# Expert routing of a decoder step: scatter, index and combine work moved between loop steps, branch order swapped

**Trace summary.** The page is one execution under the profiler, slowest core; times in us unless marked ns, Lnnn a source line. Parts: engine busy times, 40 slices in busy tenths (PEclk is TensorE's granted clock), DMA queues, the critical chain, the costliest instruction groups (busy, mean ns, idle before and its releaser), DMA issues.

```text
span 1615.2 us, 29889 instructions
## 1 busy us (share of the span) xinstructions
PE 1559.0 (97%) x12340; PEld 1387.8 (86%) x12340; DVE 934.3 (58%) x1278; ACT 741.6 (46%) x1135; POOL 268.1 (17%) x342
## 2 busy tenths in 40 slices
PE   8999999999999999999999989899999999999988
PEld 7999998999999999899999877577777777776878
DVE  4577645443244434555776376577677777776364
ACT  5232544222122224452325467566666666566352
POOL 6665401000000000306651002000000000002010
PEclk9999999999999999999999989999999999999999
DMA  5365541223122321324663508778777787778212
GB/s 197 105 145 142 166 158 66 91 96 108 71 92 91 106 93 64 124 79 121 133 149 105 183 1 308 277 274 291 265 284 281 269 297 266 283 263 331 85 48 92
DMA packets 78236, 266.39 MB, mean 165 GB/s; under 512 B 10832, under 2 KB 11352, under 8 KB 78096
## 3 DMA queue, kind: packets, MB, share of 16 engines
q1 hardware_dynamic: 63072, 219.51, 40.2%
q0 software_dynamic: 15040, 45.13, 8.8%
HBM read 243.48 MB, written 21.35 MB: 164 GB/s over the span
## 4 chain that ended last, share of the span: by engine, by line
PE 81%; issue 6%; DVE 5%; ACT 3%; DMA 2%; POOL 1%; POOLq 0%; ACTq 0%; DVEq 0%; SPq 0%
PE lin L809 65%; PE aux L809 13%; DVE zreg L2068 1%; DMA xslot<-htok,idxu 1%; DVE zreg L2071 1%; DVE h_lo L2071 1%; PE aux L1268 1%; ACT dw L1502 1%; PE aux L1157 1%; ACT h_hi L1502 1%; DVE x L2068 1%; DMA zreg<-xslot 0%; DMA wreg<-in_w_in_slabs 0%; POOL xslot L768 0%; PE aux L1159 0%
## 5 line engine op out<-in xcount | busy, mean ns | idle before, releaser
L809 PE MATMUL lin<-h_hi,whi 128*128 128x260 f32 x1616 | 427.9, 286 | 10.7 <-DVE zreg L2068 7.3
L809 PE MATMUL lin<-h_lo,whi 128*128 128x260 f32 x1616 | 421.5, 283 | 0.0
L809 PE MATMUL lin<-h_hi,wlo 128*128 128x260 f32 x1616 | 326.3, 283 | 0.0
L809 PEld LDWEIGHTS lin<-h_hi,whi 128*128 128x128 f32 x1616 | 305.7, 189 | 15.2 <-DVE wlo L2068 10.4
L809 PEld LDWEIGHTS lin<-h_lo,whi 128*128 128x128 f32 x1616 | 305.3, 189 | 0.5 <-issue 0.5
L2068 DVE TENSOR_TENSOR dw<-wreg,dw 128x1024 fp32r<-128x1024 f32 (+1 forms) x184 | 214.7, 1176 | 86.7 <-ACT dw L1502 82.1
L809 PEld LDWEIGHTS lin<-h_hi,wlo 128*128 128x128 f32 x1616 | 249.5, 189 | 0.0
L1502 ACT ACTIVATE dw<-wreg 128x1024 fp32r<-128x1024 f32 (+1 forms) x184 | 186.8, 1023 | 113.8 <-PE lin L809 106.4
L2068 DVE TENSOR_TENSOR wlo<-wreg,whi 128x1024 fp32r<-128x1024 f32 (+1 forms) x140 | 184.2, 1317 | 73.5 <-ACT whi L1502 73.5
L809 PE MATMUL lin<-dw,xg_hi 128*128 128x512 f32 (+1 forms) x768 | 208.2, 381 | 1.4 <-DVE dw L2068 1.4
L1502 ACT ACTIVATE whi<-wreg 128x1024 fp32r<-128x1024 f32 (+1 forms) x140 | 151.5, 1086 | 82.2 <-DMA wreg<-in_w_in_slabs 28.0
(11 more groups left out here) (374 smaller groups left out, 2539.3 us busy)
## 6 DMA issues: line engine op xcount, KB each, us to landing
wreg<-in_moe_gate_up_wide SPq DMA_DIRECT2D x96, 512.0 KB, 6.1
wreg<-in_moe_w_down SPq DMA_DIRECT2D x56, 512.0 KB, 5.6
wreg<-in_w_in_slabs SPq DMA_DIRECT2D x44, 512.0 KB, 3.7
ring_more<-in_moe_gate_up_wide SPq DMA_DIRECT2D x32, 512.0 KB, 5.3
wreg<-in_moe_gate_up_rest SPq DMA_DIRECT2D x32, 384.0 KB, 5.6
ring_more<-in_moe_gate_up_rest SPq DMA_DIRECT2D x32, 384.0 KB, 5.0
wreg<-in_ffn_w_gate SPq DMA_DIRECT2D x22, 512.0 KB, 3.4
wreg<-in_ffn_w_up SPq DMA_DIRECT2D x22, 512.0 KB, 3.4
```

The source lines that it names most:

```text
L809: return nc.tensor.matmul(out, lhsT, rhs, start=start, stop=stop)
```

**Old kernel.**

| what | value |
|---|---|
| median of 3 runs | 1616.74 us (1615.12 to 1619.05) |
| profiled execution, its own time | 1616.9 us |
| span of that execution | 1615.2 us |
| TensorE (PE) busy | 1559.0 us, 97% |
| VectorE (DVE) busy | 934.3 us, 58% |
| ScalarE (ACT) busy | 741.6 us, 46% |
| GpSimd (POOL) busy | 268.1 us, 17% |
| chain that ended last | PE 81%, issue 6%, DVE 5%, ACT 3%, DMA 2% |
| mean granted TensorE clock | 0.989 of full speed |

**Reference program.**

```python
def _swiglu(h, wg, wu, wd):
    return (jax.nn.silu(h @ wg) * (h @ wu)) @ wd

def _moe(h, router_w, router_b, wg, wu, wd):      # 8 experts, width 1408, top 2
    logits = (h @ router_w).astype(jnp.float32) + router_b.astype(jnp.float32)
    probs = jax.nn.softmax(logits, axis=-1)
    top_p, top_i = lax.top_k(probs, TOP_K)
    top_p = top_p / jnp.sum(top_p, axis=-1, keepdims=True)
    gates = jnp.sum(jax.nn.one_hot(top_i, N_EXPERTS) * top_p[..., None], axis=-2)
    y = jnp.zeros(h.shape, jnp.float32)
    for e in range(N_EXPERTS):
        y = y + gates[..., e:e + 1] * _swiglu(h, wg[e], wu[e], wd[e]).astype(jnp.float32)
    return y.astype(h.dtype)

def _trunk(x, p, ...):
    for i in range(DEPTH):                        # layer 0 dense, layer 1 experts
        h = _rms_norm(x, W['norm_mix_pre'][i])
        mix, ... = _mixer(h, i, W, ...)
        x = x + _rms_norm(mix, W['norm_mix_post'][i])
        h = _rms_norm(x, W['norm_ffn_pre'][i])
        f = _swiglu(h, ...) if i % 2 == 0 else _moe(h, ...)
        x = x + _rms_norm(f, W['norm_ffn_post'][i])
        gate = jax.nn.sigmoid(_rms_norm(x, W['norm_ple'][i]) @ W['ple_w_gate'][i])
        x = x + gate * (p[i] @ W['ple_w_proj'][i])
```

**Patch.** The scaling of a token group stands at slabs 1, 2, 4, 6 and 8 of expert 0 in place of 2, 4, 6, 8 and 10, signals once for each group, and GpSimd starts a group's two scatters when that group is scaled. VectorE computes the routing indices (`indices`) after the fourth slab's `low_dw` in place of before it. The combined copies stand ahead of the same step's rounding in place of one step later. The two sides of the branch on the flag change places in the program. `WEIGHTED` is as before.

```diff
-SCALED = (2, 4, 6, 8, 10)
+SCALED = (1, 2, 4, 6, 8)
...
 # GpSimd
                 if L:
-                    pool.wait_ge(htok_ok, 6)
                     pool.wait_ge(rt_idx, 2)
                     pool.wait_ge(x_zero, 16 * (NSLOT // P))
                     for t in range(5):
                         n = P if t < TT else NB
+                        pool.wait_ge(htok_ok, 5 + t + 1)
                         for k in range(2):
                             pool.indirect_dma_start(out=xslot[:, :], ...
...
 # TensorE, ScalarE and VectorE, each
-                    with pe.If(fit == 1):
-                        experts_by_slots()
-                    with pe.Else():
-                        experts_by_all()
+                    with pe.If(fit == 0):
+                        experts_by_all()
+                    with pe.Else():
+                        experts_by_slots()
...
 # ScalarE, scaled_rows
                         act.wait_ge(in0_ok, t + 2)
-                        last = cp(htok[0:n, t, :], htok[0:n, t, :], scale=rt_col[0:n, t:t + 1])
-                        if t == TT:
-                            last.then_inc(htok_ok, 1)
+                        cp(htok[0:n, t, :], htok[0:n, t, :], scale=rt_col[0:n, t:t + 1]).then_inc(htok_ok, 1)
...
 # ScalarE, experts_by_slots
                                     if n in WEIGHTED:
                                         weighted(WEIGHTED.index(n))
-                                    if n - 1 in COMBINE and COMBINE.index(n - 1) % 2:
-                                        combined_act(COMBINE.index(n - 1))
+                                    if n in COMBINE and COMBINE.index(n) % 2:
+                                        combined_act(COMBINE.index(n))
...
 # VectorE, ahead of the branch: the index work becomes a function
-                    for k in range(2):
-                        tt(rel2[:, k], oh[:, k], rel[:, :, :], ALU.mult)
-                    dve.drain()
...
+                    def indices():
+                        for k in range(2):
+                            tt(rel2[:, k], oh[:, k], rel[:, :, :], ALU.mult)
+                        dve.drain()
+                        for k in range(2):
+                            nc.vector.tensor_reduce(idxf[:, :, k], rel2[:, k], AXX, ALU.add)
+                        dve.drain()
+                        nc.vector.tensor_scalar(idxf[:, :, :], idxf[:, :, :], float(NSLOT), None, ALU.add)
+                        dve.drain()
+                        nc.vector.tensor_copy(idxu[:, :, :], idxf[:, :, :]).then_inc(rt_idx, 1)
...
+                        nc.vector.tensor_copy(idxg[:, :, :], idxf[:, :, :]).then_inc(rt_idx, 1)
+                        tt(gate7[:, :], gtmp[:, :, 2], gtmp[:, :, 3], ALU.add)
...
 # VectorE, experts_by_slots
                                     if n - 1 in WEIGHTED:
                                         summed(WEIGHTED.index(n - 1))
-                                    if n - 1 in COMBINE and COMBINE.index(n - 1) % 2 == 0:
-                                        combined_dve(COMBINE.index(n - 1))
+                                    if n in COMBINE and COMBINE.index(n) % 2 == 0:
+                                        combined_dve(COMBINE.index(n))
...
                                 if N + AHEAD < N_SPLITS:
                                     low_dw(N + AHEAD)
+                                if N == 0:
+                                    indices()
...
 # VectorE, experts_by_all
+                        indices()
```

More of the change, by code:

```diff
@@ L1993, in _ @@
                     fit = act.value_load(fitu[0:1, 0:1], min_val=0, max_val=1)
-                    with act.If(fit == 1):
+                    with act.If(fit == 0):
+                        experts_by_all()
+                    with act.Else():
                         experts_by_slots()
-                    with act.Else():
-                        experts_by_all()
                 else:
@@ L2425, in _ @@
-                    tt(gate7[:, :], gtmp[:, :, 2], gtmp[:, :, 3], ALU.add)
+                    def indices():
[8 more added lines that the diff above has]
+                        nc.vector.tensor_copy(idxu[:, :, :], idxf[:, :, :]).then_inc(rt_idx, 1)
+                        nc.vector.tensor_scalar(idxf[:, :, :], idxf[:, :, :], float(NBACK), None, ALU.min)
+                        dve.wait_ge(rt_e, 1)
+                        nc.vector.tensor_scalar(gwt[:, :, 0], gwt[:, :, 1], -1.0, 1.0, ALU.mult, ALU.add)
+                        dve.drain()
+                        for k in range(2):
+                            tt(gtmp[:, :, 2 + k], oh[:, k, :, NE - 1], gwt[:, :, k], ALU.mult)
+                        dve.drain()
+                        nc.vector.tensor_copy(idxg[:, :, :], idxf[:, :, :]).then_inc(rt_idx, 1)
+                        tt(gate7[:, :], gtmp[:, :, 2], gtmp[:, :, 3], ALU.add)
@@ L2589, in _ @@
                     fit = dve.value_load(fitu[0:1, 0:1], min_val=0, max_val=1)
-                    with dve.If(fit == 1):
+                    with dve.If(fit == 0):
+                        experts_by_all()
+                    with dve.Else():
                         experts_by_slots()
-                    with dve.Else():
-                        experts_by_all()
                 else:
```

**After the run.** Run time went down by 0.95%.

The kernel takes 1601.69 us, the median of 4 runs (1600.09 to 1602.27), beside 1617.11 us before (4 runs, one more than in the table above): 15.4 us less, a ratio of 0.9905 with a 95% interval of 0.9891 to 0.9919. The profiled execution took 1602.27 us, with a span of 1600.5 us and a mean granted clock of 0.991.

What follows compares the result with a forecast made beforehand. TensorE was taken to bound the expert layer, so only its waits could shrink. Gains of 8.8, up to 1.4, 5.5 and 0.5 summed to 16 us, less 2 for new waits, giving 1602.5 us, range 1597.5 to 1609.

Steps and rivals of the forecast that it cites:

- Rows of expert 1: TensorE at expert 1's rows: earlier scatters remove the 6.39 us wait and 2.4 us of low clock behind it; 8.8 us.
- Copies in the last expert: TensorE's waits for VectorE's copies: two of three go, a half-microsecond wait on a row sum appears; 5.5 us gained.
- Index work: Expert 0's fourth slab: its low part no longer stands behind the routing indices; up to 1.4 us gained.
- Branch: Slot path: TensorE's 2.3 us stall at the end goes, a similar one comes at the start; net gain about 0.5 us.
- Two microseconds taken off for new waits: Scatters meet the ring's first refills and the weight stream gets no pause to catch up; 2 us deducted.
- the two main terms: Gains forecast at expert 1's rows, 8.8 us, and at the copies in the last expert, 5.5 us.
- The four terms: Gains forecast for expert 1's rows, last-expert copies, index work and branch: 8.8, 5.5, up to 1.4 and 0.5; sum 16 us.

Runs made afterwards that it cites:

- the two parts alone: The kernel before with only the scatter part and the combined copies changed, index work and branch order as before: 1604.68 us, 0.9922 of before.

**Why the prediction was right.**

The forecast was 1602.5 us with a range of 1597.5 to 1609; the kernel took 1601.69, where it had taken 1617.11. The main cause of the gain is that GpSimd now scatters each token group when it is scaled, so that TensorE no longer waits 6.39 us for expert 1's rows (8.99 us with the slow products behind the wait), and that the combined copies no longer stand behind VectorE's and ScalarE's other work in their step (6.85 us in the last expert). With the scatter part put back alone the kernel took 1608.55 us and TensorE waited 4.1 us for expert 1's rows; with the copies put back alone it took 1608.46 us and the three waits returned with 5.84 us.

- **Rows of expert 1, forecast 8.8 us.** The wait of 6.39 us was to vanish with the low clock behind it. The traces show 8.99: 7.12 us at the transposes and 1.87 in the slabs behind them. The chain was read rightly: ten scatters of about 1.07 us each, 0.3 us apart, began only after the last scaled group; now eight of ten are out before it, and the loads of the rows are issued at 999.4 us, not 1013.2, 13.8 us sooner where about 15 were forecast. The first scatter went out at 973.5 us, not near 969 as forecast: the experts start 3.8 us later, mostly by the stall at the branch, which this step left out. It cost nothing, because there is room. Before, the transposes began 8.6 us after the loads were issued; as an estimate from that, the rows are now there near 1008 us, 11 us before TensorE needs them. With the scatters held until all groups were scaled, but the scaling early, the kernel took 1605.2 us and TensorE still waited 3.1 us; with the scaling at its old places and each group scattered at once, it took 1602.34 us and did not wait. The start by groups is the cause, the scaling's place is spare once it is there.
- **Copies in the last expert, forecast 5.5 us.** Slabs 12 to 23 take 23.86 us where they took 30.71: 6.85. Two of three waits went, as argued, and the third stayed, 1.15 us. The half microsecond expected as a new wait on a row sum did not come. The forecast had the copies stand behind a row sum of VectorE's; they stood as much behind the low part of a weight slab, which in turn waited 1.12 us for ScalarE's rounding. Waits make up 4.9 us of the 6.85; of the rest about 1.4 us are products that no longer run at low clock, where the forecast's sum left about 1.1 for that.
- **Index work, forecast up to 1.4 us.** TensorE no longer waits 1.42 us for the fourth slab's low part, but the first four slabs take 9.11 us after and 9.14 before: the clock is low for their first products behind the stall at the branch (granted 0.60 from 965.8 to 969.5 us), which eats the gain. With the branch put back they take 7.42 us, and with the index work put back as well 9.15: the index work is worth 1.7 us.
- **Branch, forecast 0.5 us.** TensorE's idle time where it jumps over the general path moved from the end of the slot path to its start, as argued. Mis-sized was each stall's price: with the low clock behind it the jump cost about 4 us at either place (2.54 and 1.69 at the start, 4.11 at the end), where 2.3 was read from the idle time alone. The difference is nothing clear of the noise: with the branch put back alone the kernel took 1599.97 us, within the intervals of the changed kernel's 1601.69. The Trainium skill (Runtime: NRT & Kernel Launch, "Instruction fetch mechanics") says that a taken branch to a target outside the fetched window stalls the engine until that page is fetched. The traces agree as far as TensorE stands idle for 2.01 to 2.54 us at the jump, in eight profiles; that a fetch fills this time no run here shows.
- **Two microseconds taken off for new waits.** The scatters were to meet the refills of the weight buffers, and TensorE to wait for weights. No such wait appeared; that step of the argument failed. A loss of that size came from elsewhere: 1.1 us upstream of the branch (TensorE is already 1.6 us late near 870 us, ahead of all that was moved) and 1.6 us of low clock in the last expert. Both are low clock that one execution has and another has not; that the change causes it no run shows.

So the two main terms rest on a mechanism that the runs bear out, and the closeness of the total is partly luck. The four terms gave 17.3 us in the profiles (8.99, 6.85 and 1.72, less 0.27 by the branch) where 16 were forecast, and losses of 2.6 us, which differ from execution to execution, stood in for the 2 that were taken off for another reason; that leaves the 14.7 us between the spans.

The traces' account adds up, but in the medians the parts put back one at a time leave 0.9 us of 15.4 (7.3 for the scatters, 7.2 for the copies) to the others, while those two parts alone gained 11.0, not 14.5. Runs of one kernel differ by up to 7.2 us here (1604.24 to 1611.43 with the copies put back), so the sum of the medians is not settled to better than a few microseconds.

**What to carry to other kernels.**

A queue of transfers that starts when the last of its inputs is ready should start when the first is, if the data come in groups: it is the serial issue (here 14 us for ten scatters) that then overlaps. Where one bank serves a chain of transposes and copies, the copy belongs ahead of work that has slack; the low parts and row sums of VectorE had it here, since no wait of TensorE for them came up in the last expert. A stall of TensorE can cost the slow products behind it as well as its idle time, so both belong in the price, and swapping the sides of a branch only moved such a stall here, where every run takes the same side. Before a microsecond or two are credited to an edit, profiles should be cut at instructions ahead of it, as TensorE can already be that much apart there.

**What the runs showed of the hardware.**

TensorE's clock fell with no wait in front. Busy time and granted clock (the column after POOL) in three stretches of the last expert, after the change:

```profile
1440.00:1444.00 4.00, 4.00 (x34) 3.45 (x33) 3.18 (x3) 1.91 (x2) 0.81 (x2) 1.00 1.03 392
1444.00:1448.00 4.00, 4.00 (x33) 1.90 (x35) 1.23 (x1) 2.38 (x7) 1.43 (x2) 0.57 0.34 75
1448.00:1452.00 4.00, 4.00 (x28) 2.96 (x21) 0.73 (x1) 1.62 (x3) 3.08 (x4) 1.00 0.94 349
```

and the timeline of TensorE there:

```profile
1441.61 1.85 PE L809 MATMUL aux<-gate,region_b 128*128 128x1 f32 x20
...
1445.37 3.13 PE L809 MATMUL aux<-wreg,zreg 128*32 128x256 f32 x32
```

The granted clock is 0.57 from 1444 to 1448 us, mostly the lower of its two levels, 1.2 GHz, and 32 products that take 1.93 us in the kernel with the branch undone take 3.13. Ahead of it TensorE was never idle; it ran 20 products of one column each, as it does in every one of these kernels. The same 1.6 us appeared in three of the seven profiles of the changed kernel and its variants, and not in that of before. Nor did waits of one length do the same: in the kernel with the copies undone the wait of 2.53 us left slow transposes (0.96 us) and that of 2.36 us did not (0.63).

Near 653 us, ahead of all that the change moves, one and the same wait shows both. TensorE's wait, and its busy time and granted clock (after POOL) behind it, before the change:

```profile
653.98 0.43 PE L809 MATMUL aux<-zreg,const 128*32 128x130 f32 x8 [1.65 <-DVE h_lo L2071]
...
655.00:660.00 5.00, 5.00 (x51) 4.33 (x50) 1.06 (x1) 1.17 (x3) 5.00 (x11) 1.00 0.54 142
```

and after:

```profile
652.76 0.66 PE L809 MATMUL aux<-zreg,const 128*32 128x130 f32 x8 [1.64 <-DVE h_lo L2069]
...
655.00:660.00 5.00, 5.00 (x36) 3.99 (x36) 0.00 (x0) 0.68 (x2) 5.00 (x10) 0.56 0.41 117
```

TensorE reaches one and the same product near 870 us at 868.41 us in the profile of the kernel with the copies undone and at 873.07 in that of the two parts alone, though no edit lies ahead of it. So low clock at such places is part of the scatter between executions. Why such a stretch is slow in one execution and not in another stays open.
